# A two-layer mixer on one core: the output projection in two rounds of tokens

**Trace summary.** One profiled execution on the slowest core, in us unless ns is written; L12 is line 12 of the kernel. 1 busy time (PEld: TensorE's weight loads), 2 busy tenths in 40 slices (PEclk: granted clock), 3 DMA queues, 4 the chain that ended last, 5 costly groups with the idle time before them and its releaser, 6 DMA issues.

```text
span 3037.2 us, 45569 instructions
## 1 busy us (share of the span) xinstructions
PE 2952.1 (97%) x18800; PEld 2863.9 (94%) x18800; DVE 1703.2 (56%) x2124; ACT 1089.7 (36%) x2000; POOL 907.7 (30%) x632
## 2 busy tenths in 40 slices
PE   7999999999999999999979999999999999999999
PEld 3999998999999999999969999999999999999999
DVE  5645765666644676456247555756665455443561
ACT  5243345656543211111043343466565432112010
POOL 1211121111112688544322112111111127664441
PEclk9999999999999999999999999999999999999999
DMA  5101112111110454544210111111110114334441
GB/s 222 29 32 47 33 46 60 32 44 42 37 42 29 146 172 170 190 176 154 89 45 29 32 40 40 51 50 45 38 45 31 42 45 153 118 139 167 167 153 69
DMA packets 73983, 249.76 MB, mean 82 GB/s; under 512 B 8880, under 2 KB 16176, under 8 KB 71984
## 3 DMA queue, kind: packets, MB, share of 16 engines
q1 hardware_dynamic: 41232, 142.50, 14.4%
q10 hardware_dynamic: 32544, 104.34, 9.6%
HBM read 184.41 MB, written 54.00 MB: 78 GB/s over the span
## 4 chain that ended last, share of the span: by engine, by line
PE 89%; DVE 3%; ACT 2%; DMA 2%; POOL 1%; issue 1%; DVEq 1%; ACTq 1%; SPq 0%; POOLq 0%
PE ps L500 50%; PE ps L577 15%; PE ps L750 4%; PE ps L653 4%; PE ps L727 2%; PE ps L726 2%; PE ps L737 2%; PE ps L687 1%; PE ps L790 1%; DMA c_u<-y_keep 1%; POOL w_lo L973 1%; PE ps L792 1%; PE ps L710 1%; DVE b_kl L1878 1%; PE ps L669 1%
## 5 line engine op out<-in xcount | busy, mean ns | idle before, releaser
L500 PE MATMUL ps<-h_hi,w_hi 128*128 128x384 f32 x2592 | 884.4, 341 | 18.0 <-DVE h_lo L1696 14.0
L500 PE MATMUL ps<-h_lo,w_hi 128*128 128x384 f32 x2208 | 740.5, 335 | 0.0
L500 PE MATMUL ps<-h_hi,w_lo 128*128 128x384 f32 x2208 | 740.5, 335 | 0.0
L991 POOL CAST w_hi<-w_raw 128x1024 fp32r<-128x1024 f32 (+1 forms) x156 | 155.6, 997 | 1944.0 <-PE ps L500 1916.2
L500 PEld LDWEIGHTS ps<-h_hi,w_hi 128*128 128x128 f32 x2592 | 488.7, 189 | 22.7 <-issue 22.1
L500 PEld LDWEIGHTS ps<-h_hi,w_lo 128*128 128x128 f32 x2208 | 416.4, 189 | 0.8 <-issue 0.2
L500 PEld LDWEIGHTS ps<-h_lo,w_hi 128*128 128x128 f32 x2208 | 415.6, 188 | 0.0
L993 POOL TENSOR_TENSOR w_lo<-w_raw,w_hi 128x1024 fp32r<-128x1024 f32 (+1 forms) x156 | 383.4, 2458 | 12.5
L1900 DVE TENSOR_REDUCE stat<-ps 128x1 f32<-128x1152 f32 (+1 forms) x144 | 178.1, 1237 | 190.0 <-PE ps L727 189.1
L750 PEld LDWEIGHTS ps<-b_wt,b_v 128*128 128x128 f32 x1168 | 135.8, 191 | 24.3 <-ACT b_wt L1327 24.3
L750 PE MATMUL ps<-b_wt,b_v 128*128 128x128 f32 x1168 | 147.4, 279 | 8.7 <-ACT b_wt L1327 7.5
(11 more groups left out here) (309 smaller groups left out, 5898.4 us busy)
## 6 DMA issues: line engine op xcount, KB each, us to landing
w_raw<-in_w_full SPq DMA_DIRECT2D x128, 512.0 KB, 3.7
g_keep<-stage ACTq DMA_DIRECT2D x48, 576.0 KB, 2.8
g_ring<-g_keep SPq DMA_DIRECT2D x48, 576.0 KB, 4.3
ada_late<-in_ada_late ACTq DMA_DIRECT2D x32, 512.0 KB, 3.6
c_u<-y_keep ACTq DMA_DIRECT2D x24, 576.0 KB, 7.5
pair_raw<-in_w_full SPq DMA_DIRECT2D x24, 512.0 KB, 4.6
w_raw<-in_w_half SPq DMA_DIRECT2D x48, 256.0 KB, 3.2
ada_group<-in_ada_first SPq DMA_DIRECT2D x8, 1024.0 KB, 16.3
```

Of the source, the lines that this page charges most:

```text
L500: mm = pe.matmul(ps[:, bank, 0:TILE], w[:, slot, k, :], r[:, k, cols_of(t)], start=(k == 0 and i == 0), stop=(k == kt - 1 and i == 2))
L991: pool.tensor_copy(w_hi[:, slot, 0:kt, :], raw).then_inc(w_hi_done, 1)
```

**Old kernel.**

| | value |
|---|---|
| median of three runs | 3036.77 us |
| the profiled execution | 3038.99 us |
| its span | 3037.2 us |
| PE (TensorE matmul) busy | 2952.1 us, 97% |
| DVE (VectorE) busy | 1703.2 us, 56% |
| ACT (ScalarE) busy | 1089.7 us, 36% |
| POOL (GpSimd) busy | 907.7 us, 30% |
| the chain that ended last, share of PE | 89% |

**Task.**

```python
h = rms_norm(x, norm_g) * (1.0 + scale[:, None, :]) + shift[:, None, :]
qa, ffa, fba, ia, za, ... = jnp.split(h @ w_in, split_idx, axis=-1)
...
merged = (g[:, :, 0] * (y_a @ w_br_a) + g[:, :, 1] * (y_b @ w_br_b)
          + g[:, :, 2] * (y_c @ w_br_c))
x_new = x + gate[:, None, :] * (merged @ w_out)
```

**Modification.** The eight output blocks are gone through twice: in the first round ("O") for the token tiles 0 and 1 (768 columns), in the second ("O2") for token tile 2 (384 columns). Each block is loaded and split again for the second round, in both layers. Between the layers the norm becomes two norms, `NORM_TILES[1]` over the tiles 0 and 1 and `NORM_TILES[2]` over tile 2. The ones matmuls of the first stand behind the first block of the second round, and its scaling and splitting stand among the residuals of the second round. Layer 1 then opens with two blocks on the tiles 0 and 1, with the ones matmuls of the second norm behind the first of these tiles, and takes tile 2 of both blocks afterwards.

```diff
+NORM_TILES = ((0, 1, 2), (0, 1), (2,))
+NORM_COLS = (slice(0, T), slice(0, 2 * TILE), slice(2 * TILE, T))
...
     order += [(("O", j), False, 68 + j) for j in range(KD)]
+    order += [(("O2", j), False, 68 + j) for j in range(KD)]
...
+def tiles_of(name):
+
+    return {"O": (0, 1), "O2": (2,)}.get(name[0], tuple(range(NT)))
...
             for l in range(DEPTH):
-                project_as_split(l, ("A", 0, 0), n_hi, n_lo)
-                for j in range(1, 4):
+                if l == 0:
+                    project_as_split(l, ("A", 0, 0), n_hi, n_lo, 0)
+                    project(l, ("A", 0, 1))
+                else:
+                    pe.wait_ge(n_hi, 2 * KD)
+                    pe.wait_ge(n_lo, 2 * KD)
+                    tile(l, ("A", 0, 0), 0)
+                    norm_sum(2)
+                    tile(l, ("A", 0, 0), 1)
+                    tile(l, ("A", 0, 1), 0)
+                    tile(l, ("A", 0, 1), 1)
+                    project_as_split(l, ("A", 0, 0), n_hi, n_lo, 2 * KD, tiles=(2,))
+                    tile(l, ("A", 0, 1), 2)
+                for j in range(2, 4):
                     project(l, ("A", 0, j))
...
-                        project_as_split(l, ("O", 0), o_hi, o_lo, m_hi, h_hi)
+                        project_as_split(l, ("O", 0), o_hi, o_lo, l * KD, m_hi, h_hi)
                     else:
                         project(l, ("O", j), KD, m_hi, h_hi)
-                if l + 1 < DEPTH:
-                    norm_sum(l + 1)
+                for j in range(KD):
+                    project(l, ("O2", j), KD, m_hi, h_hi)
+                    if j == 0 and l + 1 < DEPTH:
+                        norm_sum(1)
...
-                        pool.wait_ge(*done((n - 2) // NBLK, ORDER[(n - 2) % NBLK][0], NT - 1))
+                        before = ORDER[(n - 2) % NBLK][0]
+                        pool.wait_ge(*done((n - 2) // NBLK, before, tiles_of(before)[-1]))
...
                 if l:
-                    affine(l)
-                    act.wait_ge(o_store, l * (16 * KD))
+                    query_tile(l, 0, 0)
+                    for k in range(4):
+                        affine(1, k)
+                    query_tile(l, 0, 1)
+                    for k in range(4, KD):
+                        affine(1, k)
+                    act.wait_ge(o_store, l * (16 * 2 * KD))
+                    for t in range(2):
+                        gate_tile(l, 0, 0, t)
+                    query_tile(l, 0, 2)
...
+                for part in range(2):
+                    cols = NORM_COLS[1 + part]
+                    for j in range(KD):
+                        act.wait_ge(o_res, (2 * l + part) * KD + (j + 1))
+                        if l + 1 < DEPTH:
+                            norm_square(1 + part, j)
+                            act.dma_start(x_keep[j][:, cols], X[:, j, cols]).then_inc(o_store, 16)
+                            if part and j == 0:
+                                norm_rstd(1)
+                            if part and 1 <= j < 5:
+                                affine(0, 2 * j - 2)
+                                affine(0, 2 * j - 1)
+                        else:
+                            act.dma_start(x_out[:, j, cols], X[:, j, cols]).then_inc(o_store, 16)
...
                 if l:
-                    normalised(l)
+                    over_rms(1, 0)
+                    over_rms(1, 1)
+                    for k in range(KD):
+                        normed_low(1, k)
+                        if k + 2 < KD:
+                            over_rms(1, k + 2)
+                        if k in (1, 5):
+                            query_product(l, 0, k // 4)
+                    query_product(l, 0, 2)
...
+                        if l + 1 < DEPTH:
+                            if j:
+                                norm_add(1 + part, j - 1)
+                            if part and j == 1:
+                                over_rms(0, 0)
+                                over_rms(0, 1)
+                            if part and 2 <= j < 6:
+                                for k in (2 * j - 4, 2 * j - 3):
+                                    normed_low(0, k)
+                                    if k + 2 < KD:
+                                        over_rms(0, k + 2)
```

More of the change, by code:

```diff
@@ L506, in tile @@
                 n = place[l, name]
-                if t == 0:
+                if t == tiles_of(name)[0]:
                     pe.wait_ge(w_split, n + 2)
@@ L514, in project, with project_as_split @@
             def project(l, name, kt=KD, hi=h_hi, lo=h_lo):
-                for t in range(NT):
+                for t in tiles_of(name):
                     tile(l, name, t, kt, hi, lo)
-            def project_as_split(l, name, his, los, hi=h_hi, lo=h_lo):
+            def project_as_split(l, name, his, los, first, hi=h_hi, lo=h_lo, tiles=None):
                 n = place[l, name]
+                tiles = tiles or tiles_of(name)
                 pe.wait_ge(w_split, n + 2)
-                banks = [take(l, name, t) for t in range(NT)]
+                banks = {t: take(l, name, t) for t in tiles}
                 for k in range(KD):
-                    pe.wait_ge(his, l * KD + (k + 1))
-                    pe.wait_ge(los, l * KD + (k + 1))
-                    for t in range(NT):
+                    pe.wait_ge(his, first + (k + 1))
+                    pe.wait_ge(los, first + (k + 1))
+                    for t in tiles:
                         mm = product(slot_of(l, n % NBLK), banks[t], t, k, KD, hi, lo)
@@ L585, in norm_sum @@
                 pe.wait_ge(n_add, (times + 1) * (KD - 1))
-                for t in range(NT):
+                for t in NORM_TILES[times]:
                     pe.matmul(ps[:, first + t, 0:TILE], ones, n_acc[:, cols_of(t)], start=True, stop=False)
                 pe.wait_ge(n_sq_s, (times + 1) * KD)
-                for t in range(NT):
+                for t in NORM_TILES[times]:
                     mm = pe.matmul(ps[:, first + t, 0:TILE], ones, n_sq[:, 1, cols_of(t)], start=False, stop=True)
@@ L1009, in root, with norm_square @@
                 return act.activation(out, out, ACT.Exp, scale=-0.5)
-            def norm_square(times, k, tile):
+            def norm_square(times, k):
                 if k >= 2:
                     act.wait_ge(n_add, times * (KD - 1) + (k - 1))
-                act.activation(n_sq[:, k % 2, :], tile, ACT.Square).then_inc(n_sq_s, 1)
+                cols = NORM_COLS[times]
+                act.activation(n_sq[:, k % 2, cols], X[:, k, cols], ACT.Square).then_inc(n_sq_s, 1)
             def norm_rstd(times):
-                if times:
+                if times == 1:
                     act.preload_act_table_set("natural_log_exp_and_others")
@@ L1032, in _ @@
                 act.wait_ge(x_in_s[k], 16)
-                norm_square(0, k, X[:, k, :])
+                norm_square(0, k)
             norm_rstd(0)
@@ L1049, in first_affine, with affine @@
                     act.activation(h_hi[:, k, :], X[:, k, :], ACT.Copy).then_inc(n_hi, 1)
[L1051 to L1056, removed]
-                        ins = act.activation(n_h[:, k % 2, lo_:hi_], n_t[:, k % 2, lo_:hi_], ACT.Identity,
[L1058 to L1062, removed]
+            def affine(part, k):
+                n = (1 + part) * KD + k
+                act.wait_ge(n_xr, n + 1)
+                if k >= 2:
+                    act.wait_ge(n_lo, n - 1)
+                cols = NORM_COLS[1 + part]
+                for lo_, hi_, which in SEGMENTS:
+                    lo_, hi_ = max(lo_, cols.start), min(hi_, cols.stop)
+                    if lo_ < hi_:
+                        ins = act.activation(n_h[:, k % 2, lo_:hi_], n_t[:, k % 2, lo_:hi_], ACT.Identity,
+                                             bias=mod[:, 1, k, which:which + 1],
+                                             scale=amul[:, 1, k, which:which + 1])
+                ins.then_inc(n_aff, 1)
+                act.drain()
+                act.activation(h_hi[:, k, cols], n_h[:, k % 2, cols], ACT.Copy).then_inc(n_hi, 1)
             def states_in(l, h):
@@ L1517, in _ @@
                 if l:
-                    affine(l)
-                    act.wait_ge(o_store, l * (16 * KD))
+                    query_tile(l, 0, 0)
[8 more added lines that the diff above has]
+                    query_tile(l, 0, 2)
+                    states_in(l, 0)
+                    gate_tile(l, 0, 0, 2)
                 else:
                     first_affine()
-                for t in range(NT):
[L1523 to L1527, removed]
+                    for t in range(NT):
+                        query_tile(l, 0, t)
+                    states_in(l, 0)
+                    for t in range(NT):
+                        gate_tile(l, 0, 0, t)
+                for t in range(NT):
+                    gate_tile(l, 0, 1, t)
                 for t in range(NT):
@@ L1563, in _ @@
                 merged_high(l, range(KD))
```

(52 more changed lines are left out.)

**Predicted.** TensorE was taken to bound the kernel, resting for long only between the layers. The terms summed as 3036.8 - 20 - 1.5 + 6 = 3021 us, range 3013 to 3030.

**Effect.** About level: a run takes 0.38% less time than it did.

The changed kernel takes 3025.94 us, the median of five runs (3024.75 to 3028.61), against 3037.03 us for five runs of the kernel before in the same session. The ratio is 0.9962 with a 95% interval of 0.9952 to 0.9973, which is 8 to 15 us less. The profiled execution took 3024.75 us, with a span of 3023.0 us.

The account below looks back on a forecast made before the run.

Parts of the forecast that it names:

- The waits to be removed: Between the layers: 21.9 us of TensorE waits, for norm, channel groups and first query product, cut to 2 us: -20 us.
- The additional splits: 8 more weight splits per layer; in layer 0 each takes 5.0 us, 0.8 too long, for seven or eight blocks: +6 us.
- the way in which the kernel might come out slower: VectorE's scaling and GpSimd's split slow each other, 7 us per second-round layer 0 block; end near 3046 us; slower: chance 0.04.
- The two small terms: First output block needs two banks instead of three, and the last store is a third as large: together -1.5 us.

**Why the prediction was right in time and where it was wrong.**

The forecast was 3021 us in a range of 3013 to 3030 us, faster with a chance of 0.88. The kernel took 3025.94 us, 11.1 us less than before instead of 16. The direction and the range held; one step named the wrong engine as the one that pays, and its cost was 14.7 us instead of 6. That the time still fell in the range is in part luck: what could be had was also more than forecast (22.9 us against 20), which made up for a third of the error.

**The main cause of the measured gain** is that the norm between the layers is scaled and split while TensorE (the matmul engine) works on the last third of the output projection. With the scaling alone put back behind that work, and all else of the change kept, the kernel took 3036.01 us, 0.9996 of the kernel before (0.9987 to 1.0006), and TensorE waited 21.35 us before layer 1, instead of 7.31 us in the changed kernel. **The main cause that the gain is no larger** is that VectorE's work on the norm and GpSimd's splits of the weights hold each other up, which cost 14.7 us between the layers.

**The waits to be removed, -20 us.** The step read 21.9 us of waits between the layers in the profile before, and left 2 us. The profile has 18.0 us of waits there; the other 3.9 us are what follows on waiting, 2.5 us of it 16 matmuls that ran at a granted clock of 0.50 behind the wait of 9.17 us (5.3 us instead of 2.8). It was right as the size of what can be had: with GpSimd's split work nearly taken out of the way (in the second round and for the first two blocks of layer 1) the step between the layers took 22.9 us less than before, and 1.41 us of waiting was left, at the third tile of the opening block. It was wrong as the forecast of what this kernel would get: there the step between the layers gave 8.2 us. TensorE waited 7.31 us for the last low parts of the norm, 2.93 us for PSUM banks, 1.40 us at the third tile of the opening block (for nothing that the profile shows), and its matmuls ran at a granted clock of 0.50 for a time behind two of these waits.

**The additional splits, +6 us, the step that failed.** It said that in layer 0 GpSimd would need 5.0 us for a split where TensorE gives it 4.16 us, and that TensorE would wait for weights. The splits of the second round took 3.5 to 4.5 us, with up to 3.0 us for the low part and 1.78 us for the cast, and TensorE waited 0.18 us for weights. Waits for banks could have hidden more; but in the run with one operand left in PSUM, which had no bank waits, it was 0.4 us. The one that paid was VectorE. Its operations with two operands in SBUF and GpSimd's instructions hold each other up: the norm's scaling took 3.13 us beside a split and 0.95 us alone, and 0.94 us beside a split once one of its operands, the reciprocal roots, was left in PSUM, which by itself brought the kernel to 3020.22 us (ratio 0.9940, 0.9925 to 0.9955). VectorE ran late, and with it both things that TensorE needs of it, free banks and split tokens. The cost between the layers is 14.7 us, the difference in that stretch to the kernel nearly without split work there (3011.69 us, ratio 0.9912, 0.9895 to 0.9928). About 10.4 us of it are the waits named above for the norm, the banks and the weights, about 2.9 us the matmuls at half clock. The forecast had the conflict in it, as a cost of 0.8 us for each block on GpSimd's side, and as the way in which the kernel might come out slower; it charged nothing for VectorE's side in the likely case.

How the conflict spreads is shown by a run with only the low-part subtraction of the second round cut short: 3020.12 us (ratio 0.9941, 0.9926 to 0.9956), bank waits gone, yet 5.34 us of waiting before layer 1. There VectorE's last two low parts still took 4.62 us beside the splits for layer 1. With two plain copies in place of that subtraction the time stayed (3028.76 us, ratio 0.9965, 0.9953 to 0.9976): most of VectorE's operations took 1.79 us there. The Trainium skill states the rule behind it in "SBUF — State Buffer", section "SBUF: two separate sides": a pair of ports, one owner at a time, for a whole instruction. By that rule a VectorE operation with one of its two operands in PSUM should pass freely, and the trace agrees (0.94 us inside a subtraction of 2.99 us).

**The two small terms, -1.5 us.** The first output block starts with two PSUM banks instead of three, and the last store is a third as large. In layer 1, where both act alone, the stretch from the last split ahead of the output projection to the end went from 118.0 to 116.5 us: 1.5 us. Of this 0.5 is the wait at the start (1.39 to 0.92 us), and 1.0 the end. The second round itself cost layer 1 nothing: a split of 1.04 + 2.40 us fits in a tile of 4.16 us, and TensorE did not wait there.

The stretches account for 8.2 + 1.5 = 9.7 us. The measured ratio allows 8 to 15 us, so no further cause is needed.

**What to carry to other kernels.**

Work hidden under TensorE has a price on the engine that does it, so add up that engine's time with its neighbours at work, not with its durations from a quiet stretch. Where VectorE and GpSimd both work on SBUF, look for one VectorE operation at two durations (here 0.95 and 3.13 us), and ask which of the two engines the critical path hangs on: here GpSimd had time to spare, and VectorE's delay was TensorE's. Where a bank is free, an operand that ScalarE writes anyway can be left in PSUM; the scaling then wasn't held by GpSimd any more, and that was worth 4 to 6 us of 3026 (4.3 us by the stretch between the layers, 5.7 us by the medians), with no work removed.

**What the runs showed of the hardware.**

- A VectorE operation held by GpSimd shows in the trace as a longer duration, not as a wait: a multiplication over 128x768 took 3.13 us instead of 0.95, ending 0.80 to 0.83 us after GpSimd's subtraction. A view of waits or of idle time alone doesn't show it.
- GpSimd instructions with one input held VectorE too (1.79 us instead of 0.95 beside casts and copies of 128x1024), and were held themselves (1.04 to 1.78 us).
- A multiplication 128x768 with one operand in two PSUM banks took 0.94 us, against 0.95 us with both in SBUF: reading PSUM cost nothing here.
